# Strassen loop of a hybrid decoder layer: three weight differences of each block move from VectorE to GpSimd

### Which function is being tuned?

```python
h2 = rms_norm(x, norm2_gain[layer]) * (1 + sc2) + sh2
ffn = (jax.nn.silu(h2 @ ffn_w_gate[layer]) * (h2 @ ffn_w_up[layer])) @ ffn_w_down[layer]
x = x + g2 * ffn
```

### What does the change do?

The first three `t1` calls of each block leave DVE's list. GpSimd gets a loop at the end of its list that, for each block and each of the first three groups, waits until both pieces have landed and forms T1 in place. A semaphore `t1_sum` counts these sums. ACT's cast of a T1 piece (1, 3, 6) and DVE's `t2` wait for it. Since GpSimd reads the slot of B11, and `lo_at` of B11 is what gives that slot free, `lo_at` of pieces 0, 2 and 5 waits for the sum as well. `w_sum` now counts 17 DVE sums in a block in place of 20. The fourth group's `t1` stays on DVE. A semaphore is saved elsewhere by counting `sel_ready` on `consts`.

```diff
         def sums_of(n, p):
 
-            first = sorted(p for js in SET1 for p in js[1:])
+            first = sorted([js[2] for js in SET1] + [SET1[3][1]])
             if p in first:
-                return first.index(p) + 1 + 20 * n
+                return first.index(p) + 1 + 17 * n
...
+        def t1_of(n, p):
+
+            return [p in js[:2] for js in SET1[:3]].index(True) + 1 + 3 * n
+
+        T1_POOL = [js[1] for js in SET1[:3]]
+        B11_POOL = [js[0] for js in SET1[:3]]
...
-                if p in SUMMED and not down:
+                if p in T1_POOL and not down:
+                    act.wait_ge(t1_sum, t1_of(n, p))
+                elif p in SUMMED and not down:
                     act.wait_ge(w_sum, sums_of(n, p))
...
-            def lo_at(n, p):
+            def lo_at(n, p, down=False):
+                if p in B11_POOL and not down:
+                    dve.wait_ge(t1_sum, t1_of(n, p))
                 dve.wait_ge(w_hi, chunk_of(n, p) + 1)
...
-                dve.wait_ge(w_sum, sums_of(n, first))
+                if j < 3:
+                    dve.wait_ge(t1_sum, t1_of(n, first))
+                else:
+                    dve.wait_ge(w_sum, sums_of(n, first))
...
-            t1(0, 0)
...
-            t1(0, 1)
...
-            t1(0, 2)
...
-                t1(n + 1, 0)
...
-                t1(n + 1, 1)
...
-                t1(n + 1, 2)
...
+            for n in range(NFB - 1):
+                for b11, p, _ in SET1[:3]:
+                    for q in (b11, p):
+                        pool.wait_ge(stage_in[q % NRING], landed_at(n, q))
+                    g.tensor_tensor(slot_of(p), slot_of(p), slot_of(b11), ALU.subtract).then_inc(t1_sum, 1)
```

More of the change, by code:

```diff
@@ L270, in hybrid_layer @@
         ada_acc = sem("ada_acc")
-        sel_ready = sem("sel_ready")
         s_pe, s_max, s_exp, p_done, t_pe, t_act, t_dve, o_pe, o_sb, ss_acc = (sem(n) for n in (
@@ L291, in hybrid_layer @@
         w_sum, x_sum, xs_hi, xs_lo = sem("weights_summed"), sem("x_summed"), sem("x_sums_hi"), sem("x_sums_lo")
+        t1_sum = sem("t1_summed")
         g_ready, gt_pe, silu_ff, c22_done = sem("g_ready"), sem("g_transposed"), sem("silu_ff"), sem("c22_done")
@@ L389, in sums_of @@
         def sums_of(n, p):
-            first = sorted(p for js in SET1 for p in js[1:])
+            first = sorted([js[2] for js in SET1] + [SET1[3][1]])
             if p in first:
-                return first.index(p) + 1 + 20 * n
+                return first.index(p) + 1 + 17 * n
             for j, (b21, t3, b22, t4) in enumerate(SET2):
                 if p in (t3, t4):
-                    return 8 + 3 * j + (1 if p == t3 else 3) + 20 * n
+                    return 5 + 3 * j + (1 if p == t3 else 3) + 17 * n
+        def t1_of(n, p):
+            return [p in js[:2] for js in SET1[:3]].index(True) + 1 + 3 * n
+        T1_POOL = [js[1] for js in SET1[:3]]
+        B11_POOL = [js[0] for js in SET1[:3]]
         SUMMED = [p for js in SET1 for p in js[1:]] + [p for js in SET2 for p in js[1::2]]
@@ L851, in _ @@
                     small_columns()
-            pe.wait_ge(sel_ready, 1)
+            pe.wait_ge(consts, 2)
             pe.wait_ge(forget_ready, 3)
@@ L1723, in forget_gates @@
                 then(v.tensor_tensor_scan(fl[0:NH, :], fb[:, :], fa[:, :], 0.0, ALU.mult, ALU.add))
-                dve.wait_ge(sel_ready, 1)
+                dve.wait_ge(consts, 2)
                 v.tensor_copy(cumb[0:NH, :], fl[0:NH, :]).then_inc(forget_ready, 1)
@@ L2222, in _ @@
             g_upper(n)
-            lo_at(n + 1, 0)
+            lo_at(n + 1, 0, True)
             c21(n, True)
             g_lower(n)
-            lo_at(n + 1, 1)
+            lo_at(n + 1, 1, True)
             n = NFB - 1
@@ L2231, in _ @@
                 if e + 1 < GCH and e >= 1:
-                    lo_at(n, e + 1)
+                    lo_at(n, e + 1, True)
                 down_out(n, e, e)
@@ L2292, in _ @@
                     then(last)
-            last.then_inc(sel_ready, 1)
+            last.then_inc(consts, 1)
             def sum_squares(n, dst):
```

### Where does the old version spend its time?

One profiled execution on the slowest core, in us unless ns is written; L12 is line 12 of the kernel. 1 busy time (PEld: TensorE's weight loads), 2 busy tenths in 40 slices (PEclk: granted clock), 3 DMA queues, 4 the chain that ended last, 5 costly groups with the idle time before them and its releaser, 6 DMA issues.

```text
span 2367.6 us, 28777 instructions
## 1 busy us (share of the span) xinstructions
PE 2317.0 (98%) x10544; PEld 1868.4 (79%) x10544; DVE 1640.9 (69%) x2057; ACT 832.5 (35%) x1147; POOL 82.5 (3%) x80
## 2 busy tenths in 40 slices
PE   6999999999999999999999999999999999999998
PEld 5877787788876788788878787878787878887877
DVE  5976876587757433666777777776868686868683
ACT  4233324343236322343333333333424242424232
POOL 0012100021001000000000000000000000000000
PEclk8999999999999999999999999999999999999999
DMA  9976681677640143234444445353445353545452
GB/s 341 321 263 222 238 306 61 230 237 262 205 145 19 53 161 98 86 110 143 162 134 156 159 151 166 126 179 129 161 133 186 124 180 122 166 142 170 138 164 81
DMA packets 233745, 392.36 MB, mean 166 GB/s; under 512 B 16441, under 2 KB 108063, under 8 KB 232520
## 3 DMA queue, kind: packets, MB, share of 16 engines
q1 hardware_dynamic: 233672, 391.39, 49.8%
HBM read 382.93 MB, written 11.03 MB: 166 GB/s over the span
## 4 chain that ended last, share of the span: by engine, by line
PE 85%; DVE 7%; issue 3%; ACT 2%; DMA 2%; SPq 1%; DVEq 0%; ACTq 0%
PE PS L1057 11%; PE PS L1059 10%; PE PS L1058 10%; PE PS L1112 7%; PE PS L1114 7%; PE PS L1113 7%; PE PS L676 6%; PE PS L678 6%; PE PS L677 6%; PE PS L840 2%; PE PS L683 2%; PE PS L684 2%; PE PS L685 2%; PE PS L816 2%; DVE acc_first L1611 1%
## 5 line engine op out<-in xcount | busy, mean ns | idle before, releaser
L1452 ACT ACTIVATE whi<-stage 128x1024 fp32r<-128x1024 f32 x368 | 390.7, 1062 | 840.6 <-PE PS L1059 444.8
L2000 DVE TENSOR_TENSOR wlo<-stage,whi 128x1024 fp32r<-128x1024 f32 x368 | 449.8, 1224 | 181.0 <-ACT whi L1452 181.0
L1057 PE MATMUL PS<-whi,xc_hi 128*128 128x512 f32 x1216 | 480.8, 395 | 3.2 <-DVE g_tok L2102 2.2
L1059 PE MATMUL PS<-whi,xc_lo 128*128 128x512 f32 x1216 | 474.7, 390 | 0.0
L1058 PE MATMUL PS<-wlo,xc_hi 128*128 128x512 f32 x1216 | 474.3, 390 | 0.0
L1560 DVE TENSOR_TENSOR wlo<-stage,whi 128x1024 fp32r<-128x1024 f32 x136 | 173.1, 1274 | 217.8 <-ACT whi L1230 217.7
L676 PE MATMUL PS<-hhi,whi 128*128 128x512 f32 x768 | 311.3, 405 | 7.5 <-DVE wlo L1560 4.6
L678 PE MATMUL PS<-hhi,wlo 128*128 128x512 f32 x768 | 303.0, 395 | 0.0
L677 PE MATMUL PS<-hlo,whi 128*128 128x512 f32 x768 | 302.8, 394 | 0.0
L1230 ACT ACTIVATE whi<-stage 128x1024 fp32r<-128x1024 f32 x136 | 144.2, 1062 | 437.9 <-PE PS L678 308.6
L1057 PEld LDWEIGHTS PS<-whi,xc_hi 128*128 128x128 f32 x1216 | 228.1, 188 | 77.4 <-DVE wlo L2000 7.5
(11 more groups left out here) (297 smaller groups left out, 2481.7 us busy)
## 6 DMA issues: line engine op xcount, KB each, us to landing
stage<-in_ffn_w_up SPq DMA_DIRECT2D x168, 512.0 KB, 4.0
ada_ring<-in_ada_w SPq DMA_DIRECT2D x128, 512.0 KB, 4.9
stage<-in_ffn_w_gate SPq DMA_DIRECT2D x128, 512.0 KB, 3.7
stage<-in_ffn_w_down SPq DMA_DIRECT2D x88, 512.0 KB, 4.6
stage<-in_w_in SPq DMA_DIRECT2D x80, 512.0 KB, 6.1
ada_first<-in_ada_w SPq DMA_DIRECT2D x64, 512.0 KB, 6.7
stage<-in_w_out SPq DMA_DIRECT2D x32, 512.0 KB, 3.7
xnat<-in_x SPq DMA_DIRECT2D x4, 1024.0 KB, 8.0
```

The source lines that it names most:

```text
L1057: mm(PS[:, b, :], x_hi, w, start=start, stop=False)
L1059: return mm(PS[:, b, :], x_lo, w, start=False, stop=stop)
L1452: f(whi[:, p % NW, :, :].rearrange("p k n -> p (k n)"), slot_of(p), ACT.Copy).then_inc(w_hi, 1)
L2000: v.tensor_tensor(wlo[:, p % NW, :, :].rearrange("p k n -> p (k n)"), slot_of(p), whi[:, p % NW, :, :].rearrange("p k n -> p (k n)").bitca ...
```

### How fast was the old version?

| | |
|---|---|
| median of 3 runs (lowest to highest) | 2367.39 us (2367.34 to 2368.73) |
| the profiled execution's own time | 2369.26 us |
| its span, first to last instruction | 2367.6 us |
| mean granted TensorE clock | 0.993 of full speed |
| PE busy | 98% |
| PEld busy | 79% |
| DVE busy | 69% |
| ACT busy | 35% |
| POOL busy | 3%, 80 instructions, nothing after 800 us |
| DMA queue of the kernel | 49.8% of 16 engines |

### What was expected?

PE bounds the loop, with 0.2 us to spare in DVE's answer. Stalls of 1.9 + 0.8 + 1.0 + 0.1 - 0.1 = 3.7 us at nine boundaries (33) plus 1 for the first block give +34: 2401.5 us, range 2383 to 2421.

### Faster or slower?

Run time went up by 1.5%.

The changed kernel takes 2402.77 us (median of 4 runs, 2400.29 to 2407.76) against 2368.06 us before: a ratio of 1.0149, 95% interval 1.0131 to 1.0167, so 34.7 us slower. 2401.5 had been forecast. The profiled execution took 2407.76 us, the slowest of the four, with a span of 2406.1 and the same granted clock of 0.993. Against the profiled execution of before it is 38.5 us longer, and this is the sum that the trace has to explain.

A forecast was written before the change was run, and what follows sets the result against it.

The forecast's parts named there:

- What bounds the kernel: In the loop, PE bounds the time; DVE's `lo` is finished 0.2 us before PE needs it in every piece.
- The removal is worth 1 us: Taking 30 sums off DVE gains 0.1 us at each of 9 boundaries, 1 us at most.
- Neither wait on `g_tok` vanished: Rival: lighter DVE ends PE's waits at `c12` and `g_upper`, -11 us, 2356 us; chance 0.05.
- The length of a sum: A POOL sum of 128x1024 takes 2.5 us, lower bound 2.3; the skill's figure gives 2.35 and +30 us.
- Group 0: At a boundary, POOL's sum holds `minus_t4`, so `lo(34)` is late for PE: loss 1.9 us with restart.
- Group 1: POOL follows `lo(0)` and holds `lo(1)`, so `c12` frees its bank late: loss 0.8 us per boundary with restart.
- the other order: POOL's group 1 sum comes first and holds `lo(0)`: 1.9 us in place of 0.8 per boundary.
- Group 2: POOL follows `lo(2)` and holds `t2(0)`, delaying `lo(3)`: loss 1.0 us; 1.4 if `lo(2)` is behind POOL.
- The near tie of group 1: Group 1 lands within 0.2 us of `lo(0)`'s start; rival with ties reversed: 5.2 per boundary, +48 us, 2415; chance 0.19.
- The first block: T1 of groups 0 and 1 fits into DVE's idle gaps there; whole block costs 1 us (0 to 3).
- The range: 2383 to 2421 us, covering the forecast's bounds (+26 to +42), the ties (+48, up to 53) and group 0 alone (+16).
- The rule of the ports: `lo`, `t2` and `minus_t4` (two SBUF tiles) collide with POOL sums; instructions reading PSUM don't. No-collision rival: 2366 us, chance 0.10.

The follow-up runs named there:

- the memset kernel: The changed kernel with each GpSimd sum replaced by three memsets of the same slot, T1 left out: 2365.78 us, ratio 0.9992 to the kernel before.
- the copies: The changed kernel with each GpSimd sum replaced by two copies of the B11 slot, T1 left out: 2380.16 us, ratio 1.0058 to the kernel before.
- a half: The changed kernel with group 0 back on DVE, other sums cut into 128x512 halves, each released by a `lo`: 2365.51 us, ratio 0.9989 to before.

### Why was the prediction right?

The mechanism was right and the experiments show it; that the number came so close is in part luck, as the terms below tell.

- *What bounds the kernel.* Right: with every `lo` within 0.2 us of PE's need, each long hold reached PE. The trace after has PE waiting 27.2 us for `wlo`, where it had waited for none.
- *The removal is worth 1 us.* Right within what was measured: the memset kernel, which keeps only the removal, is 2 us below before with an interval that touches zero, and in its trace a boundary is 0.1 us shorter, as forecast. Neither wait on `g_tok` vanished in it.
- *The length of a sum.* 2.5 us taken, 2.39 measured. The estimate of 2.35, worked out in the prediction from the 4497 ns for 2048 elements in the Trainium skill (GPSIMD Engine Reference, Elementwise — side-by-side cycle accounting), was nearer.
- *Group 0.* 1.9 us forecast, 1.8 measured with this group alone. The shorter sum accounts for 0.1.
- *Group 1.* 0.8 forecast for the order behind `lo(0)`. The gap before piece 1 rose from 0.65 us between matmul starts to 1.24, so 0.6. The mechanism was as told: `lo(1)` held for the rest of the sum, `c12` behind it. For the other order 1.9 was given and 1.7 came: 2.1 at `lo(0)`, less the 0.4 that PE no longer waits for `c12`.
- *Group 2.* This step failed. I had `lo(2)` go first and POOL hold `t2(0)` behind it, a loss of 1.0, with POOL first at 1.4 as a rival. In the trace POOL is first at all nine boundaries and `lo(2)` is the one held: POOL starts at 1575.58, while `c12` runs until 1576.0, and `lo(2)` takes 3.06 us. PE's gap there was 0.95 us, 0.7 above the usual 0.23; where group 1 is ahead of `lo(0)` the loss is 1.5 to 1.8. What was off is the landing of piece 6. I took 4.6 us from issue to landing, and it took 3.5 to 3.8 at all nine.
- *The near tie of group 1.* It was given as a single throw for all nine boundaries. It is thrown at each: 5 fell as forecast at 3.1 in all, 4 the other way at 5.3. The forecast of 3.7 lies between the two, since I had sized the cheaper kind 0.6 too high.
- *The luck in the total.* By my own terms, with the orders that the trace shows, the sum would have been 5 x 4.1 + 4 x 5.2 + 1 = 42 us (4.1 is 3.7 with 1.4 in place of 1.0 for group 2). The forecast of 34 came out as two errors that cancel: the cheaper kind too dear, and the dearer kind left out. And 2401.5 lies 1.3 us from the median, but the forecast for the profiled execution, 2403.3, lies 4.5 us below its 2407.76.
- *The first block.* 1 us forecast with 0 to 3, 0.4 measured. `lo(0)` was held to 3.06 us by group 1 there, but PE had other products to do and didn't wait; only the hold of `lo(2)` reached it.
- *The range.* Its lower bound for the forecast has a slip: sums of 2.3 us take 3 x 0.2 off the 3.7, which leaves 3.1 and not 2.9. The last 5 us above the ties, up to +53, have no working. The measured time is far from both ends.
- *The rule of the ports.* The Trainium skill (SBUF — State Buffer, Who interferes with whom) says that a VectorE instruction with two SBUF inputs collides with a GpSimd instruction that reads SBUF and not with one that only writes, and that a VectorE instruction with at most one SBUF input doesn't collide. The memsets (no hold), the copies (held) and `c22` beside a half (not held) agree in all three cases. The prediction also has from there that whoever issues first keeps the ports, and the earlier trace rows go beyond that: `lo` was issued at 234.03, POOL's second sum started at 234.23, and `lo` was held behind it and two more.

### What carries over to other kernels?

An idle engine isn't free if it shares something with the engine that it relieves: here 2.4 us of POOL work that reads SBUF cost PE 0.6 to 1.8 us, by where it fell, while the three sums of 1.14 us taken from DVE at a boundary gained 0.1 us together, since DVE's list was paced by its waits. Before moving work, look in the trace for places where both engines ran at once and read the held durations; they were there, some 800 us ahead of the loop. If the work is worth moving, let it start on the progress of the other engine and not on the arrival of its data, cut to the length of the gap, and then use the slot that it leaves.

### What did the runs show of the hardware?

- POOL's price for 128x1024 float32: 2.39 us for a difference of two tiles (changed kernel), 1.04 for a copy, 0.96 for a memset.
- A DVE instruction of 128x1024 with two SBUF inputs that was held ends 1.08 us after POOL's sum does, in all but one of the 30 holds of the changed kernel (`minus_t4`, issued at 1561.52, ends at 1564.95, POOL's sum at 1563.87). The exception is a shorter instruction of 128x256.
- Mostly the engines take turns. Where the second half waits for the first, DVE got in between them (2.31 us, and then the next one held), and in the earlier trace rows DVE and POOL alternate. In the earlier trace rows they don't: `lo`, issued at 234.03 in the first of four sums, is held to the end of the fourth. In the code the sums of both places are the same ones, each with its own wait for ACT, so a wait between the sums isn't what tells them apart. What decides is not shown here.
- Cutting the hold in two recovered 9.6 of the 34.7 us, nearly all of it at groups 1 and 2.
- The order of two events 0.03 or 0.04 us apart (1697.55 against 1697.58, and 1570.33 against 1570.29) decides 2.2 us of a boundary. With the order fixed by a wait, all boundaries were of the cheaper kind.
